# Weight slots freed by halves, a wait ahead of the second weight group, and three steps of the front placed anew

## The chip, the cores and the metric

One core of a Trainium2 chip runs the whole program. The metric is the device time of one execution in microseconds, the median of several runs. A profile of one execution stands beside it.

## The reference, cut to what matters

One layer of an encoder on 1024 tokens of width 1024, all in float32. `modulate` is an RMS norm with a scale and a shift that come from the vector `c`; the shift and scale of the first one are the first 2048 columns of `mod`.

```python
mod = silu(c) @ ada_w + ada_b
sh1, sc1, g1, sh2, sc2, g2 = split(mod, 6)
h = modulate(x, norm1_g, sh1, sc1)
u = h @ w_in
...
mixed = concat(conv_mixer(...), chunk_attention(...)) @ w_out
x = x + g1 * mixed
h2 = modulate(x, norm2_g, sh2, sc2)
x = x + g2 * moe(h2, router_w, router_b, w1, b1, w2, b2)
```

`moe` sends each token to its top 4 of 32 experts. An expert computes `u = xs @ w1 + b1`, clamps, forms `glu * sigmoid(1.702 * glu) * (lin + 1)`, and multiplies by `w2` (1024 x 1024) with `b2`; `w1` is 1024 x 2048. The results are weighted by the gates and summed per token.

## The kernel before, in words

Each engine has its own hand-written program, and semaphores order them. SP issues most transfers, in the order of its program: an instruction that waits holds all transfers behind it.

**The front.** SP loads x in two pieces (L382), the first 2048 columns of `ada_w` in four pieces of 2 MB (`ada_first`, L385, two k-tiles each) and the first chunk of `w_in` in two halves (`stage`, L388), in this order. ScalarE takes the sum of squares of each row of x and a root (L961 to L964). VectorE builds the modulation sum `ada_acc` in eight steps of 128 x 2048 (`ada_step`, L1187 to L1203): step n waits for its piece of `ada_first` and for step n-1. After steps 0 and 1 it takes the reciprocal of the root (L1214) and scales the eight tiles of x (L1217, semaphore `s_xn`), and then does steps 2 to 7. TensorE transposes the scaled x tile by tile (L597); after the second of these rounds it sums `ada_acc` over the partitions, 16 small products (L604, 32 instructions), once `s_adastep` tells that all eight steps are done. VectorE adds the bias (`mod_col`, L1222 to L1224). Then eight rounds follow, one for each k-tile: ScalarE writes `h_full` (L973) and its rounded copy `op_hi` (L976), VectorE the rest, `op_lo` (L1227, `s_hlo`). ScalarE may write `h_full` of round k only after VectorE's `op_lo` of round k-2.

A weight chunk is split in the same way: `write_hi` on ScalarE (L316), `write_lo` on VectorE and on POOL (L322, called through `lo_part`, L1174 and L504), each for its own k-tiles (`V_KT`, `P_KT`); VectorE's share is a piece of three k-tiles and a piece of one. VectorE does the split of chunk 0 right after step 7 (L1220). SP reloads a half of `stage` with the next chunk when VectorE and POOL have both split it (`load_chunk`, L394 to L399), and loads `near_bias` after that (L406). The projection products (L578) wait for the whole of `op_hi` and `op_lo` and for the split of their chunk.

**The expert passes.** After routing, a loop of 33 passes runs on every engine, each pass one expert with n blocks of 64 rows (n is 1 to 6; a short pass with n = 1 stands after each of the longer ones until the last passes, which have n = 2). The tokens of an expert are gathered from HBM by POOL (L530, `xg`) in tiles of 128 rows, one pass ahead, transposed by TensorE (`turn_x`, L841, semaphore `x_ps`, two increments a tile) and copied by ScalarE (`xT`, L1121). The gathers of the first pass come before the loop.

A pass has three steps (L903, L914, L926): two with halves of `w1` and one with `w2`, each a product of 8 k-tiles for every block (`products`, L885, 32 instructions of L896). The product's last instruction raises `m_done`. VectorE adds the bias and frees the bank (`add_bias`, L1599, `m_free`); TensorE may run two blocks ahead of it (`room`, L899). The weights have three slots `wt[0..2]`, one for each step. SP's program in a pass is: weights(0), weights(1), biases(0), weights(2), biases(1), biases(2) (L481 to L486). `weights(s)` first waits until the whole step s of the pass before is done:

```python
def weights(s):
    sp.wait_ge(m_done, w0 + n_p * (s + 1) + 1)
    for h in range(2):
        kt = slice(HK * h, HK * h + HK)
```

The two halves h are the k-tiles 0 to 3 and 4 to 7, with a semaphore of their own, and each is two transfers of 1 MB (steps 0 and 1) or one of 2 MB (step 2).

Of the kernel before, what the change touches and what calls it, by code (L numbers as in the profile page):

```python
# [80 lines left out]
def layer(nc, x, c, ada_w, ada_b, norm1_g, w_in, conv_w, conv_b, ln_g, ln_b, q_g, k_g, rel_bias, w_out,  # L81
          norm2_g, router_w, router_b, w1, b1, w2, b2, consts, rel_ext, mod_dram, h2_dram, out):
    with ExitStack() as ctx:
# [13 lines left out]
        def sem(name):  # L97
            return ctx.enter_context(nc.semaphore(name))
# [143 lines left out]
        def bank(i):  # L242
            return pair[i // 2][:, i % 2 * CW:(i % 2 + 1) * CW]
# [11 lines left out]
        s_xroot, s_xn = sem("s_xroot"), sem("s_xn")  # L255
        s_adastep, s_modp, s_modc, s_modr, s_modst = (sem(n) for n in ("s_adastep", "s_modp", "s_modc", "s_modr", "s_modst"))
        s_modfree = sem("s_modfree")
        s_xT, s_hfull, s_hhi, s_hlo = sem("s_xT"), sem("s_hfull"), sem("s_hhi"), sem("s_hlo")
        s_tile, s_tfree = sem("s_tile"), sem("s_tfree")
        s_gsig, s_uz = sem("s_gsig"), sem("s_uz")  # L260
# [14 lines left out]
            sem(n) for n in ("s_nm", "s_gex", "s_mk", "s_rk", "s_cn", "s_cv", "s_pf", "s_sl", "s_tb", "s_tab", "s_iota"))  # L275

        m_done = sem("m_done")
        m_free = sem("m_free")
        glu_ok, sig_ok, act_ok = sem("glu_ok"), sem("sig_ok"), sem("act_ok")
        aT_ps, aT_ok = sem("aT_ps"), sem("aT_ok")  # L280
# [35 lines left out]
        def write_hi(act, C):  # L316
            for h in range(2):
                tiles = slice(HK * h, HK * h + HK)
                act.wait_ge(s_stage[h], 16 * (C + 1))
                act.activation(w_hi[C % 2][:, tiles, :], stage[:, tiles, :], ACT.Copy).then_inc(s_hi, 1)  # L320
# [51 lines left out]
        def _(sp):  # L372
# [77 lines left out]
            with sp.Fori(0, ps.count) as p:  # L450
                ex = sp.value_load(tab[0:1, bass.ds(p + 1, 1)], min_val=0, max_val=E - 1)
                n, n2, B = ps.begin(p)
                n_p, w0 = ps.n_p, ps.w0

                def weights(s):
                    sp.wait_ge(m_done, w0 + n_p * (s + 1) + 1)
                    for h in range(2):
                        kt = slice(HK * h, HK * h + HK)
                        if s < 2:
                            for g in range(2):  # L460
                                sp.dma_start(wt[s][:, kt, g * CW:(g + 1) * CW],  # L461
                                             w1_v[bass.ds(ex, 1), :, kt, g, s * CW:(s + 1) * CW].rearrange("e p k n -> (e p) k n")
                                             ).then_inc(s_wt[s][h], 16)
                        else:
                            sp.dma_start(wt[s][:, kt, :], w2_v[bass.ds(ex, 1), :, kt, :].rearrange("e p k n -> (e p) k n")
                                         ).then_inc(s_wt[s][h], 16)

                def biases(s):
                    sp.wait_ge(m_free, w0 + n_p * (s + 1) + 2)
                    for h in range(2):  # L470
                        rows = slice(h * HB, (h + 1) * HB)
                        if s < 2:
                            for g in range(2):
                                lo = g * D + s * CW + h * SQ
                                sp.dma_start(bias[s][rows, g * SQ:(g + 1) * SQ], b1[bass.ds(ex, 1), lo:lo + SQ].to_broadcast([HB, SQ])
                                             ).then_inc(s_bias[s], 16)
                        else:
                            sp.dma_start(bias[s][rows, :], b2[bass.ds(ex, 1), h * CW:(h + 1) * CW].to_broadcast([HB, CW])
                                         ).then_inc(s_bias[s], 16)

                weights(0)  # L481
                weights(1)
                biases(0)
                weights(2)
                biases(1)
                biases(2)  # L486
                ps.end()
# [77 lines left out]
        def _(pe):  # L565
# [25 lines left out]
            for k in range(KT):  # L591
                if k == 0:
                    pe.wait_ge(s_xn, TT)
                if k >= 2:
                    pe.wait_ge(s_hfull, k - 1)
                for i in range(TT):
                    last = pe.transpose(pair[k % 2][:, i * P:(i + 1) * P], x_rows[:, i, k * P:(k + 1) * P], ident)  # L597
                last.then_inc(s_xT, 1)
                if k == 1:

                    pe.wait_ge(s_adastep, KT)
                    pe.wait_ge(s_cols, 1)
                    for j in range(16):
                        last = pe.matmul(bank(6)[:, j:j + 1], ada_acc[:, j * P:(j + 1) * P], ones[:, 0:1], start=True, stop=True)  # L604
                    last.then_inc(s_modp, 1)

# [219 lines left out]
            for r, col in enumerate((5, 1, 4)):  # L826
                pe.matmul(bank(4)[0:1, r * TABW:(r + 1) * TABW], cand[:, col:col + 1], sel[:], start=True, stop=True)
            pe.matmul(bank(4)[0:1, 3 * TABW:3 * TABW + 2], ones[0:CAND, 0:1], cand[:, 0:2], start=True, stop=True).then_inc(m_done, 1)
            pe.matmul(bank(5)[:, 0:TABW], base_rep[:], sel[:], start=True, stop=True).then_inc(s_tb, 1)


# [35 lines left out]
            with pe.Fori(0, ps.count) as p:  # L867
# [17 lines left out]
                def products(s, b, kts):  # L885
# [10 lines left out]
                            last = pe.matmul(dst[g * HB:(g + 1) * HB, :], lhs, w_k, start=(k == 0), stop=(k == KT - 1))  # L896
                    return last

                def room(s, b):  # L899

                    pe.wait_ge(m_free, B * NS + n * s + (b + 1))

                def first_step(b):  # L903
                    room(0, b)
                    if b % 2 == 0:
                        pe.wait_ge(x_ok, M * 2 + (b + 2))
                    products(0, b, range(KT)).then_inc(m_done, 1)
                    if b == 0:
                        pe.wait_ge(x_ok, (M + m) * 2)
                        for c in range(MAXB):  # L910
                            with pe.If(n2 > 2 * c):
                                find(c, M + m + c)

                def second_step(b):  # L914
                    room(1, b)
                    products(1, b, range(KT)).then_inc(m_done, 1)
                    if b == 0:
                        pe.wait_ge(dup_go, p + 1)
                    if b % 2 == 0:
                        turn_acts(0, b)  # L920
                    if b == 0:
                        for h in range(2):
                            last = pe.matmul(bank(7)[:, 16 + 2 * MAXB * h:16 + 2 * MAXB * (h + 1)], twice[:, h, :], s_mid[:].rearrange("p b v -> p (b v)"), start=True, stop=True)
                        last.then_inc(dup_ps, 1)

                def third_step(b):  # L926
                    room(2, b)
                    if b % 2 == 0:
                        pe.wait_ge(aT_ok, B * 2 + (b + 2))
                        products(2, b, range(HK))  # L930
                        turn_acts(1, b)
                        if b == 0:
                            pe.wait_ge(idx_all, p + 2)
                            pe.wait_ge(g_in, (M + m + m2) * 16)
                            with pe.If(n2 > 0):
                                turn_x(0, M + m)
                        pe.wait_ge(aT_ok, B * 2 + n + (b + 2))
                        products(2, b, range(HK, KT)).then_inc(m_done, 1)
                    else:
                        pe.wait_ge(aT_ok, B * 2 + n + (b + 2))  # L940
                        products(2, b, range(KT)).then_inc(m_done, 1)
                    if b == 0:
                        for c in range(1, MAXB):
                            with pe.If(n2 > 2 * c):
                                turn_x(c, M + m + c)
# [10 lines left out]
        def _(act):  # L956
# [5 lines left out]
                act.drain()  # L962
            act.drain()
            act.activation(stat[:, 8:16], stat[:, 0:8], ACT.Sqrt, bias=eps_col, scale=1.0 / D).then_inc(s_xroot, 1)  # L964
            write_hi(act, 0)


# [205 lines left out]
        def _(ve):  # L1173
            def lo_part(C):  # L1174
                before_trunk_split(ve, C)
                write_lo(ve, C, V_KT, s_lo)
# [34 lines left out]
            ada_step(0)  # L1211
            ada_step(1)
            ve.wait_ge(s_xroot, 1)
            ve.reciprocal(stat[:, 0:8], stat[:, 8:16])  # L1214
            ve.drain()
            for i in range(TT):
                ve.tensor_scalar(x_rows[:, i, :], x_rows[:, i, :], stat[:, i:i + 1], None, ALU.mult).then_inc(s_xn, 1)  # L1217
            for n in range(2, 8):
                ada_step(n)
            lo_part(0)  # L1220
            ve.wait_ge(s_modp, 1)
            ve.tensor_tensor(mod_col[:], bank(6)[:, 0:16], cols[:, V_ADA:V_ADA + 16], ALU.add)  # L1222
            ve.drain()
# [1 line left out]
            for k in range(KT):  # L1225
                ve.wait_ge(s_hhi, k + 1)
                ve.tensor_tensor(op_lo[:, k, :], h_full[k % 2][:], op_hi[:, k, :].bitcast(F32), ALU.subtract).then_inc(s_hlo, 1)  # L1227
            ve.wait_ge(s_hlo, KT)
            ve.memset(uT[:, :, 0:KC - 1], 0.0)

# [447 lines left out]
```

## Time and profile before

| what | us |
|---|---|
| median of 3 runs | 2654.76 |
| lowest and highest run | 2654.12, 2658.82 |
| the profiled execution | 2654.48 |
| its span in the trace | 2652.7 |

The span runs from the first to the last instruction of the program in the trace; the rest of the profiled execution's time lies around it. PE is TensorE, PEld its weight loads, DVE is VectorE, ACT is ScalarE, POOL is GpSimd, and SP issues transfers. A q behind an engine's name is its sequencer (branches, waits, issues). L12 is line 12 of the kernel before. An arrow `<-` in a tile's name points from what is written to what is read; in a list of waits it points to what ended the wait. A transfer's landing is given as microseconds from its issue.

### The profile page before, as it was taken

Reading aid. Unit: us, or ns where it says so; the run is one execution under the profiler, and the core shown is the slowest. Engines: PE = TensorE matmul, PEld = TensorE weight load, DVE = VectorE, ACT = ScalarE, POOL = GpSimd, SP = SyncE. Lnnn points to the kernel's source line nnn. Section 1 sums busy time; section 2 is a strip of 40 time slices with the busy share of each in tenths; the row PEclk is TensorE's granted clock in tenths of the full one; section 3 lists DMA queues with packets and bytes.
Section 4 is the critical chain, followed back from the end, with each engine's and each line's share of the span. In section 5 each row is a group of like instructions: output and inputs, shape, how many; then the busy total and the mean of one; then the engine's idle time right before and its main releaser. Section 6 shows DMA issues by size and latency. Waiting matters only on the chain.

```text
span 2652.7 us, 38338 instructions
## 1 busy us (share of the span) xinstructions
PE 2436.1 (92%) x11831; PEld 1115.5 (42%) x11832; DVE 1054.4 (40%) x2394; ACT 400.6 (15%) x839; POOL 231.3 (9%) x171
## 2 busy tenths in 40 slices
PE   2799978897799999999899999999999999999998
PEld 2567745577333333333333333333333333333332
DVE  5449989665223232232322332332232332332332
ACT  4202145522010001010010000001001001001000
POOL 1201100000001010100101010010110110110100
PEclk9899969997799999999999999999999999999999
DMA  7441010033636467484937685959989979989994
GB/s 274 159 148 43 32 38 1 25 118 98 234 135 218 173 191 267 115 280 141 312 131 231 229 292 163 335 178 322 302 266 323 309 259 325 303 261 319 315 313 144
DMA packets 246618, 551.89 MB, mean 208 GB/s; under 512 B 15528, under 2 KB 42116, under 8 KB 243499
## 3 DMA queue, kind: packets, MB, share of 16 engines
q1 hardware_dynamic: 224908, 485.47, 51.8%
q0 software_dynamic: 21664, 65.82, 10.1%
q8 instruction: 28, 0.46, 0.1%
q14 instruction: 18, 0.14, 0.0%
HBM read 521.06 MB, written 30.18 MB: 208 GB/s over the span
## 4 chain that ended last, share of the span: by engine, by line
PE 74%; DVE 9%; issue 5%; DMA 4%; DVEq 3%; SPq 3%; ACT 2%; POOL 0%; POOLq 0%; ACTq 0%
PE pair L896 57%; PE pair L578 8%; DVE acc L1285 2%; PE pair L877 2%; SPq L461 2%; PE pair L848 2%; DMA xg<-h_dram,g_idx 1%; PE pair L838 1%; DVE ada_acc L1202 1%; DVE onehot L1561 1%; DVEq L1558 1%; DMA bias<-in_exp_b 1%; DMA ada_first<-in_ada_w 1%; PE pair L685 1%; PE pair L699 1%
## 5 line engine op out<-in xcount | busy, mean ns | idle before, releaser
L896 PE MATMUL pair<-wt,xT 128*64 128x512 f32 x5184 | 1169.8, 609 | 28.7 <-issue 20.6
L896 PEld LDWEIGHTS pair<-wt,xT 128*64 128x64 f32 x5184 | 380.0, 140 | 756.0 <-issue 749.8
L1605 DVE TENSOR_TENSOR ut<-pair,bias 128x512 f32<-128x512 f32 x243 | 168.0, 691 | 1180.4 <-PE pair L896 1068.3
L896 PE MATMUL pair<-wt,aT 128*64 128x512 f32 x2592 | 574.5, 595 | 10.0 <-ACT aT L1136 10.0
L896 PEld LDWEIGHTS pair<-wt,aT 128*64 128x64 f32 x2592 | 179.9, 137 | 349.7 <-issue 337.6
L551 POOL DMA_INDIRECT out<-yst,s_cur x81 | 127.4, 1573 | 1395.1 <-DVE yst L1620 1383.5
L1146 ACT ACTIVATE sg<-ut 128x256 f32<-128x256 f32 x162 | 67.4, 416 | 983.5 <-DVE ut L1610 980.7
L1136 ACT ACTIVATE aT<-pair 128x256 f32<-128x256 f32 x162 | 55.8, 382 | 705.7 <-PE pair L877 705.7
L1285 DVE SCALAR_TENSOR_TENSOR acc<-uT,taps,acc 128x1024 f32<-128x1024 f32 x116 | 154.9, 1335 | 1.8
L578 PE MATMUL pair<-w_hi,op_hi 128*128 128x512 f32 x320 | 129.9, 406 | 6.0 <-ACT op_hi L1078 4.7
L578 PE MATMUL pair<-w_hi,op_lo 128*128 128x512 f32 x320 | 126.9, 397 | 0.0
L578 PE MATMUL pair<-w_lo,op_hi 128*128 128x512 f32 x320 | 126.7, 396 | 0.0
L530 POOL DMA_INDIRECT xg<-h_dram,g_idx x52 | 51.1, 982 | 484.1 <-DVE s_nxt L1574 461.6
L1616 DVE TENSOR_TENSOR act_r<-ut,sg 128x256 f32<-128x256 f32 x162 | 68.9, 425 | 24.4 <-issue 10.4
L838 PE MATMUL pair<-rhs,onehot 128*128 128x4 f32 x416 | 58.7, 264 | 20.1 <-DVE onehot L1561 19.8
L325 POOL TENSOR_TENSOR w_lo<-stage,w_hi 128x512 fp32r<-128x512 f32 (+1 forms) x14 | 42.3, 3030 | 382.0 <-ACT w_hi L320 382.0
L838 PEld LDWEIGHTS pair<-rhs,onehot 128*128 128x128 f32 x416 | 54.4, 205 | 48.6 <-DVE onehot L1561 37.3
L1613 DVE SCALAR_TENSOR_TENSOR ut<-ut 128x256 f32<-128x256 f32 x162 | 68.9, 425 | 12.7
L848 PE MATMUL pair<-cst,xg 128*128 128x128 f32 x416 | 57.3, 283 | 16.8 <-DMA xg<-h_dram,g_idx 15.6
L578 PEld LDWEIGHTS pair<-w_hi,op_hi 128*128 128x128 f32 x320 | 61.6, 193 | 20.5 <-ACT op_hi L1078 5.1
L877 PEld LDWEIGHTS pair<-cst,act_r 128*128 128x128 f32 x324 | 33.6, 140 | 84.3 <-issue 84.3
L1121 ACT ACTIVATE xT<-pair 128x512 f32<-128x512 f32 x104 | 56.8, 595 | 77.3 <-PE pair L848 76.7
(233 smaller groups left out, 1781.5 us busy)
## 6 DMA issues: line engine op xcount, KB each, us to landing
wt<-in_exp_w SPq DMA_DIRECT2D x264, 1024.0 KB, 12.0
wt<-in_exp_w SPq DMA_DIRECT2D x66, 2048.0 KB, 9.4
bias<-in_exp_b SPq DMA_DIRECT2D x264, 64.0 KB, 9.8
ada<-in_ada_w POOLq DMA_DIRECT2D x16, 1024.0 KB, 5.3
stage<-in_w_in SPq DMA_DIRECT2D x10, 1024.0 KB, 7.2
bias<-in_exp_b SPq DMA_DIRECT2D x66, 128.0 KB
ada_first<-in_ada_w SPq DMA_DIRECT2D x4, 2048.0 KB, 23.9
x_rows<-in_x SPq DMA_DIRECT2D x2, 2048.0 KB, 11.5
```

The source lines that it names most:

```text
L551: pool.indirect_dma_start(out_half, bass.IndirectOffsetOnAxis(ap=s_cur[:, b // 2, b % 2:b % 2 + 1], axis=0), yst[b][:], None, compute_op=A ...
L578: last = pe.matmul(dst, u(k), v(k), start=start and k == kts[0] and i == 0, stop=stop and k == kts[-1] and i == 2)
L838: last = pe.matmul(dst[:, 4 * b:4 * b + 4], onehot[b][:, t, :], rhs[:, t, :], start=(t == 0), stop=(t == TT - 1))
L848: last = pe.transpose(bank((7, 2)[half])[:, k * P:(k + 1) * P], xg[b][:, col:col + P], ident)
L877: last = pe.transpose(bank(5 + b % 2)[:, k * P:(k + 1) * P], act_r[b][:, k * P:(k + 1) * P], ident)
L896: last = pe.matmul(dst[g * HB:(g + 1) * HB, :], lhs, w_k, start=(k == 0), stop=(k == KT - 1))
L1121: act.activation(xT[b][:, 4 * half:4 * half + 4, :], bank((7, 2)[half]).rearrange("p (k n) -> p k n", n=P), ACT.Copy).then_inc(x_ok, 1)
L1146: act.activation(sg[:], ut[:, 0:SQ], ACT.Sigmoid, scale=ALPHA).then_inc(sig_ok, 1)
L1285: ve.scalar_tensor_tensor(dst, src, w_tap, acc[:], ALU.mult, ALU.add).then_inc(s_dve, 1)
L1605: ve.tensor_tensor(ut[:], u_bank(s, b), bias[s][:], ALU.add).then_inc(m_free, 1)
L1613: ve.scalar_tensor_tensor(ut[:, SQ:], ut[:, SQ:], 1.0, ut[:, 0:SQ], ALU.add, ALU.mult)
L1616: ve.tensor_tensor(act_r[b][:], ut[:, SQ:], sg[:], ALU.mult).then_inc(act_ok, 1)
```

## The change

Five edits. (1) `weights(s)` waits for each half of a slot by itself: the first half for a new semaphore `m_half`, which every product raises after its k-tiles 0 to 3, the second half for `m_done` as before. (2) In each pass SP waits for `x_ps >= 2` between weights(0) and weights(1); from the second pass on that holds already. (3) The eight scalings of x go from VectorE to ScalarE, ahead of the split of chunk 0. (4) Step 7 of the modulation sum is two instructions of 1024 columns, and TensorE's first eight column sums wait for the first of them alone. (5) VectorE's split of chunk 0 goes from behind step 7 into the loop of `op_lo`, one piece after round 0 and one after round 2.

```diff
                 def weights(s):
-                    sp.wait_ge(m_done, w0 + n_p * (s + 1) + 1)
                     for h in range(2):
+                        if h:
+                            sp.wait_ge(m_done, w0 + n_p * (s + 1) + 1)
+                        else:
+                            sp.wait_ge(m_half, w0 + n_p * (s + 1) + 1)
                         kt = slice(HK * h, HK * h + HK)
...
                 weights(0)
+                sp.wait_ge(x_ps, 2)
                 weights(1)
...
-                    pe.wait_ge(s_adastep, KT)
+                    pe.wait_ge(s_adahalf, 1)
                     pe.wait_ge(s_cols, 1)
                     for j in range(16):
+                        if j == 8:
+                            pe.wait_ge(s_adastep, KT)
                         last = pe.matmul(bank(6)[:, j:j + 1], ada_acc[:, j * P:(j + 1) * P], ones[:, 0:1], start=True, stop=True)
...
+            pe.sem_inc(m_half, 1)
...
+                def both_halves(s, b):
+
+                    products(s, b, range(HK)).then_inc(m_half, 1)
+                    products(s, b, range(HK, KT)).then_inc(m_done, 1)
...
-                    products(0, b, range(KT)).then_inc(m_done, 1)
+                    both_halves(0, b)
...
-                    products(1, b, range(KT)).then_inc(m_done, 1)
+                    both_halves(1, b)
...
-                        products(2, b, range(HK))
+                        products(2, b, range(HK)).then_inc(m_half, 1)
...
-                        products(2, b, range(KT)).then_inc(m_done, 1)
+                        both_halves(2, b)
...
             act.activation(stat[:, 8:16], stat[:, 0:8], ACT.Sqrt, bias=eps_col, scale=1.0 / D).then_inc(s_xroot, 1)
+            act.wait_ge(s_xinv, 1)
+            for i in range(TT):
+                act.activation(x_rows[:, i, :], x_rows[:, i, :], ACT.Copy, scale=stat[:, i:i + 1]).then_inc(s_xn, 1)
             write_hi(act, 0)
...
-            ve.reciprocal(stat[:, 0:8], stat[:, 8:16])
-            ve.drain()
-            for i in range(TT):
-                ve.tensor_scalar(x_rows[:, i, :], x_rows[:, i, :], stat[:, i:i + 1], None, ALU.mult).then_inc(s_xn, 1)
-            for n in range(2, 8):
+            ve.reciprocal(stat[:, 0:8], stat[:, 8:16]).then_inc(s_xinv, 1)
+            for n in range(2, 7):
                 ada_step(n)
-            lo_part(0)
+            ve.wait_ge(s_ada_first[3], 16)
+            ve.wait_ge(s_adastep, 7)
+            for cols_h, done in ((slice(0, 1024), s_adahalf), (slice(1024, 2048), s_adastep)):
+                ve.scalar_tensor_tensor(ada_acc[:, cols_h], ada_first[:, 7, cols_h], c_act[:, 15:16], ada_acc[:, cols_h],
+                                        ALU.mult, ALU.add).then_inc(done, 1)
...
                 ve.tensor_tensor(op_lo[:, k, :], h_full[k % 2][:], op_hi[:, k, :].bitcast(F32), ALU.subtract).then_inc(s_hlo, 1)
+                if k in (0, 2):
+                    ve.wait_ge(s_hi, halves(0, k // 2))
+                    cut = V_KT[k // 2]
+                    ve.tensor_tensor(w_lo[0][:, cut, :], stage[:, cut, :], w_hi[0][:, cut, :].bitcast(F32), ALU.subtract).then_inc(s_lo, 1)
```

## Rows read from the trace of the kernel before

**Rows 1.** The page: engine table of the span, and chain that ended last by engine

```profile
PE 2436.1 (92%) x11831; PEld 1115.5 (42%) x11832; DVE 1054.4 (40%) x2394; ACT 400.6 (15%) x839; POOL 231.3 (9%) x171
...
PE 74%; DVE 9%; issue 5%; DMA 4%; DVEq 3%; SPq 3%; ACT 2%; POOL 0%; POOLq 0%; ACTq 0%
```

**Rows 2.** Chain that ended last, 0 to 80 us: start us, us, what

```profile
5.26 17.75 DMA ada_first<-in_ada_w
...
24.44 2.35 DVE ada_acc L1202
...
27.65 4.72 DVE x_rows L1217 x7
...
34.73 2.36 DVE ada_acc L1202
...
44.56 3.18 DVE ada_acc L1202
47.78 7.00 PE pair L604 x32
...
74.22 5.83 PE pair L578 x14
```

**Rows 3.** DMA issues at 5.74, 7.30 and 9.67 us: KB, us to landing

```profile
ada_first<-in_ada_w SPq DMA_DIRECT2D x1, 2048.0 KB, 22.2
...
ada_first<-in_ada_w SPq DMA_DIRECT2D x1, 2048.0 KB, 25.6
...
ada_first<-in_ada_w SPq DMA_DIRECT2D x1, 2048.0 KB, 28.2
```

**Rows 4.** Timeline of the front by engine: start, us, instruction, idle before and releaser

```profile
32.43 3.67 PE L597 MATMUL pair<-cst,x_rows 128*128 128x128 f32 x16 [23.99 <-DVE x_rows L1217]
...
42.65 8.37 POOL L325 TENSOR_TENSOR w_lo<-stage,w_hi 128x512 fp32r<-128x512 f32 x2 [42.16 <-ACT w_hi L320]
...
47.65 5.59 DVE L325 TENSOR_TENSOR w_lo<-stage,w_hi 128x1536 fp32r<-128x1536 f32 x2
...
56.57 1.06 ACT L976 ACTIVATE op_hi<-h_full 128x1024 fp32r<-128x1024 f32 x1
...
59.84 1.23 DVE L1227 TENSOR_TENSOR op_lo<-h_full,op_hi 128x1024 fp32r<-128x1024 f32 x1 [0.95 <-ACT op_hi L976]
...
88.42 2.35 DVE L325 TENSOR_TENSOR w_lo<-stage,w_hi 128x1536 fp32r<-128x1536 f32 x2
```

**Rows 5.** Start of the passes: wt issue of 669.91; chain and timeline; xg of 2382; page's biases

```profile
wt<-in_exp_w SPq DMA_DIRECT2D x1, 1024.0 KB, 16.1
...
676.81 9.41 DMA xg<-h_dram,g_idx
...
685.61 4.34 SPq L475 DMA_DIRECT2D bias<-in_exp_b  x4
...
688.27 0.60 ACT L1121 ACTIVATE xT<-pair 128x512 f32<-128x512 f32 x1 [0.26 <-PE pair L848]
...
692.88 7.09 PE pair L896 x32
...
xg<-h_dram,g_idx POOLq DMA_INDIRECT x1, 7.3
...
bias<-in_exp_b SPq DMA_DIRECT2D x264, 64.0 KB, 9.8
```

**Rows 6.** Waits of TensorE, 640 to 2653 us: us in total, times, longest

```profile
PE pair L848 <- DMA xg<-h_dram,g_idx: 15.6, 5, 11.7
...
PE pair L896 <- DVE ut L1605: 1.8, 2, 1.1
```

**Rows 7.** Chain that ended last, products of the expert passes

```profile
860.81 8.79 PE pair L896 x32
870.58 34.48 PE pair L896 x160
...
2182.75 10.04 PE pair L896 x32
```

More of the change, by code:

```diff
@@ L257, in layer @@
         s_modfree = sem("s_modfree")
+        s_xinv, s_adahalf = sem("s_xinv"), sem("s_adahalf")
         s_xT, s_hfull, s_hhi, s_hlo = sem("s_xT"), sem("s_hfull"), sem("s_hhi"), sem("s_hlo")
@@ L277, in layer @@
         m_done = sem("m_done")
+        m_half = sem("m_half")
         m_free = sem("m_free")
```

## The prediction

> **What bounds the kernel now.** I read the page's engine table and chain first [rows 1]: TensorE is busy 92% of the span and carries 74% of the chain that ends last. Only two things can move the end: work that TensorE waits for, and the length of its own work. The kernel has an attention front and then the expert passes.
>
> The chain of waits over the first 80 us shows what TensorE waits for in the front [rows 2]. It runs through the first transfer of ada_w, VectorE's step 1 (L1202), VectorE's scaling of x (L1217), steps 2 to 7 of the modulation sum, TensorE's column sums (L604), and eight rounds that make the split operand, to the first projection product at 74.22. The reader is to see the scaling standing between step 1 and step 2. The DMA view gives the landings of the other three pieces of ada_w [rows 3]: 5.74+22.2 = 27.9, 7.30+25.6 = 32.9 and 9.67+28.2 = 37.9 us. Step 2 begins at about 32.3, 4.4 us after its data. In the timeline [rows 4], POOL's split of the first weight chunk (42.65 to 51.0) lies beside VectorE's last step, which takes 3.18 in place of 2.36 [rows 2], and beside VectorE's own split, 5.59 for the two pieces that take 2.35 later.
>
> In the expert passes the view of waits is read for TensorE: it waits for gathers (xg) 15.6 us in all, of which 11.7 is the first one, and for the bias addition (ut) 1.8 us in two places [rows 6]. No row names a weight transfer as what TensorE waited for. That is the main thing: the slots that this change hands back earlier are not what ends a wait.
>
> **The front, step by step.** Eight scalings leave VectorE. Step 1 ends at 26.8 [rows 2], the reciprocal takes 0.2 more, and step 2 now waits for its data at 27.9. Steps are 2.46 apart ((44.56-34.73)/4, [rows 2]): 2 at 28.0, 3 at 30.5, 4 at 33.0 (data 32.9), 5 at 35.4, 6 at 38.0 (data 37.9), 7 at 40.4. Step 7 is now two halves; a half of 1024 columns I price at 1.25, between half of 2.36 and the 1.23 of a two-input operation of that size plus a little [rows 2, 4]. The first half ends at 41.7, and TensorE starts its sums there, not at 47.78: **6.0 us earlier**. The second half ends at 42.95; TensorE needs it after half of 7.00, at 45.2 [rows 2]. It begins before POOL's 42.65, so POOL's split is a small cost at most; were it caught behind POOL's first piece it would still end near 45. Without that cover the two halves would cost up to 1 us, so the front gives 4.9 to 6.1, and I take 6.0.
>
> ScalarE's eight scalings cost 1.06 each by its copy of the same size [rows 4], 27.0 to 35.5. They hide behind steps 2 to 7: TensorE needs the scaled x for 16 transposes of 3.67 in all [rows 4], so they may end as late as 41.7-3.7 = 38.0, or 1.38 each. Behind them on ScalarE's queue is the split of w_in, whose data land later (POOL's split, which follows it, starts at 42.65 [rows 4]): nothing is delayed. The Trainium skill ("ScalarE: Activation LUTs", Rules for kernel authors) says that multiplications belong on VectorE and not on ScalarE; by it the move would be a loss of about 3 us (8 x 1.06 against 8 x 4.72/7) if x were on the path, and in these rows it isn't.
>
> The weight split (two VectorE pieces, 2.35 without POOL [rows 4]) goes into rounds 0 and 2 of the operand loop. VectorE is idle 0.95 of each round [rows 4]; the large piece, about 1.75, pushes the next op_lo back by 0.8, and ScalarE asks for that one only a round later, so this costs 0 to 0.2. The reload of `stage` on SP's queue waits for the split: its first half goes out about 2 us later than now, its second about 5 us later, with near_bias behind them; the next chunk is needed when ScalarE ends the rounds, now about 68, and a half lands in some 7 us, so 58+7 = 65 is in time. All later work of the front follows these events and moves along.
>
> **The first gathers.** SP now waits for the first two half transposes of x before the second weight group, with all biases queued behind it; DMAs of group 0 go out as before. The last gather lands 9.41 after its issue, at 686.2, and the last DMA of group 0 lands at 669.91+16.1 = 686.0 [rows 5]: nearly all that ran beside the gathers was group 0, which stays. So the gain is at least nothing; at most it is 9.4-7.3 = 2.1, the gather with a lighter queue [rows 5]. I take **0.5**, near the first end, for that reason. The Trainium skill ("DMA: Bandwidth & Descriptors", Queues, rings and completion order) has each DMA engine take turns between queues with work; by that the gathers already get their turns, and the gain would be the last half microsecond alone. The cost: SP goes on at about 688.2, when ScalarE takes the second half [rows 5]; four weight issues (some 2 us), four bias issues (4.34) and a landing of 9.8 end at about 704.5 [rows 5]. Now they land at 685.61+4.34+9.8 = 699.8, just ahead of the product's end at 700.0. VectorE's first bias addition is thus up to 5 us late, but TensorE has two more blocks to go: it needs the freed bank at 692.88+7.09+1+7.1 = 708. Cost 0; without that cover it would be 4.5.
>
> **Half slots.** The first half of a weight slot is asked for half a product (3.5 us, [rows 5]) earlier. Where a short pass makes the transfers a solid train, weights and the biases behind them land up to 3.5 earlier. TensorE's two waits for the bias addition, 1.8 in all [rows 6], go; bounds 0 and 1.8, and I take **1.8**, since the longest is 1.1. For the rest the gain is nothing: TensorE waits for gathers (3.9 us after the first, [rows 6]) whose transfers share with an equally full queue as before. The added wait on SP in each pass is met at once after the first. Each of the 243 products gets one more semaphore increment on an instruction that is there already. The four increments inside the 160 instructions of [rows 7] cost nothing: 34.48 for five products, less than five times 7.09.
>
> **The sum.** 6.0+0.5+1.8 = 8.3 us off the profiled 2654.48 (span 2652.7 and 1.8 around it) gives 2646.2; the median of the runs stands 0.28 higher, so **2646.4**. The unknown on both sides is TensorE's clock. A product that takes 7.09 takes 8.79 or 10.04 at the start of short passes [rows 5, 7], where the granted clock falls to its lower level (1.2 of 2.4 GHz) after the waits for the row finding. There are some 15 such products; two of them going from one length to the other is 2.5 us, and I allow 3 each way.
>
> **The rivals.**
> *Clock.* All passes start some 8 us earlier, and the low stretches fall anew. Against a large effect: they would have to go the same way. For: the excess differs from 1.7 to 3.0 for like products. With four products lengthened, +5: 2651.5. Chance 0.18.
> *Scaling late.* If ScalarE needed 1.9 per tile it would end at 42.2, TensorE's sums begin at 45.9, and the gain of the front be 1.9: 2650.6. The point is 1.38; the row of 1.06 speaks against. Chance 0.06. The Trainium skill's rule on ScalarE, named above, points this way.
> *Gate.* Biases of the first pass land after 708, and TensorE stands at its third block; 3 us late gives 2649.4. Chance 0.03.
> *Slower: increments inside products.* If TensorE pauses d at each added increment, 243 d comes on top: it decides from 34 ns (8.3/243), and over 56 ns the kernel is slower by more than 0.2%; at 100 ns, 2670.7. Against it stands [rows 7]; for it, that an increment halfway through a sum into one bank isn't among these rows. Chance 0.04.
> *Gathers freed.* The waits for gathers go as well, for the transfers have moved ahead of them: 3.9 more, 2642.5. Against: the queue stays full. Chance 0.08.
> *Front not shortened* (the change does not do what it says: another event before the sums ends last): 2652.5. Against it is that no other engine's work reaches 41.7 in the chain. Chance 0.03.
>
> **The numbers.** The forecast has 0.58. A measurement of this kernel can tell about 0.2%, 5.3 us: faster means below 2649.5. Forecast (nearly all of it), gathers freed, and a part of the others give 0.70; clock, late scaling, gate and front 0.25; increments and a bad clock 0.05. The range adds the bounds: 4.9 to 6.1, 0 to 1.8, 0 to 2.1 and 3 either way, 1.9 to 13 us off: 2641.5 to 2653.
>
> **What would show it.** Right: no scaling between steps 1 and 2; column sums at about 41.7; first projection product near 68.3; last gather near 685.7; no PE wait for the bias addition; expert products still 7.09 and five in 34.5. Wrong: transposes of x ending after 41.7; a start of the products with a gap at each half; a wait for weights or biases in the first pass; or slowed products of another total.

## The result, and the profile after

The changed kernel takes **2636.35 us** (median of 6 runs, 2629.5 to 2638.07) where the kernel before takes 2656.24 (6 runs, 2653.6 to 2660.53): ratio 0.9919, 95% interval 0.9904 to 0.9934, or 17.5 to 25.5 us less. The direction was forecast, the size was not: 8.3 us off and a range that ended at 2641.5. The profiled execution took 2636.74, its span 2634.9, against 2654.48 and 2652.7.

The page after, engine table and chain by engine, against [rows 1]:

```profile
PE 2431.0 (92%) x11831; PEld 1113.5 (42%) x11832; DVE 1045.1 (40%) x2387; ACT 409.4 (16%) x847; POOL 227.8 (9%) x171
...
PE 78%; DVE 8%; issue 4%; DMA 3%; DVEq 3%; ACT 2%; SPq 0%; POOL 0%; POOLq 0%; ACTq 0%
```

TensorE's work is the same and its share of the chain is larger. What left the chain is SP's sequencer: 3% before, 0% after. The argument ahead had that 3% on show [rows 1] and made nothing of it.

The chain of waits, 0 to 80 us, against [rows 2] (start us, us, what; the last transfer of ada_w, step 7's first half at L1237, column sums at L612, first projection product at L584):

```profile
10.49 28.18 DMA ada_first<-in_ada_w
38.70 2.36 DVE ada_acc L1219
...
41.16 1.29 DVE ada_acc L1237
...
42.49 7.00 PE pair L612 x32
...
68.93 11.24 PE pair L584 x41
```

No scaling of x stands in this chain any more. The sums begin 5.29 us earlier, the first projection product 5.3, the first expert product 6.76 (686.12 against 692.88, [rows 5]).

Waits of TensorE, 640 to 2653 us, against [rows 6] (us in total, times, longest):

```profile
PE pair L847 <- DVE onehot L1583: 17.6, 22, 8.4
PE pair L857 <- DMA xg<-h_dram,g_idx: 13.7, 5, 11.4
```

No row for the bias addition is left. The first wait for gathers is 11.4 where it was 11.7; the others, from 697 us on, fell from 3.9 to 2.3.

So the front gave 6.8 us and the expert passes, unexpectedly, 11 more. Here is where those 11 lie in the profiled pair. The 243 products, each from its first instruction to its last with the waits inside it, take 6.6 us less (1827.0 to 1820.4); what stands between them takes 4.5 less (121.5 to 117.1). Between the products, the waits for the bias addition fall from 1.8 to 0 and those in the row findings (TensorE on VectorE's `onehot`) from 11.4 to 9.2, idle time with no wait on show (`issue`) grows by 1.2, and the rest is work that got shorter. Inside the products lie the waits for gathers, 3.9 to 2.3: TensorE transposes the gathered rows between the two halves of a product of step 2.

To compare runs I add up what each product longer than 7.3 us takes beyond 7.06. This **excess** falls from 111.9 to 105.7. It holds other work inside step 2, the slowed products of the short passes, and the gathers' waits too, so it must not be added to them; without them it is 108.0 and 103.4.

### The profile page after: what moved, and what is told of

It is laid out like the page before. It is cut to its first block, busy times and chain, and to the rows that moved or that the text cites. A ratio compares the mean times of both kernels' runs of the same rounds, so it can differ in the third digit from the quotient of the medians.

```text
span 2634.9 us, 38339 instructions
## 1 busy us (share of the span) xinstructions
PE 2431.0 (92%) x11831; PEld 1113.5 (42%) x11832; DVE 1045.1 (40%) x2387; ACT 409.4 (16%) x847; POOL 227.8 (9%) x171
## 4 chain that ended last, share of the span: by engine, by line
PE 78%; DVE 8%; issue 4%; DMA 3%; DVEq 3%; ACT 2%; SPq 0%; POOL 0%; POOLq 0%; ACTq 0%
PE pair L905 59%; PE pair L584 9%; PE pair L886 2%; PE pair L857 2%; DMA xg<-h_dram,g_idx 2%; DVE acc L1307 2%; PE pair L847 1%; DMA ada_first<-in_ada_w 1%; DVE onehot L1583 1%; PE pair L693 1%; DVEq L1580 1%; PE pair L707 1%; PE pair L798 1%; DVE ut L1627 1%; PE pair L720 1%
## 5 line engine op out<-in xcount | busy, mean ns | idle before, releaser
L905 PE MATMUL pair<-wt,xT 128*64 128x512 f32 x5184 | 1164.7, 607 | 27.7 <-issue 21.8
L584 PE MATMUL pair<-w_hi,op_hi 128*128 128x512 f32 x320 | 129.8, 406 | 6.3 <-ACT op_hi L1095 4.7
L584 PE MATMUL pair<-w_lo,op_hi 128*128 128x512 f32 x320 | 126.8, 396 | 0.0
L584 PE MATMUL pair<-w_hi,op_lo 128*128 128x512 f32 x320 | 126.7, 396 | 0.0
L584 PEld LDWEIGHTS pair<-w_hi,op_hi 128*128 128x128 f32 x320 | 61.5, 192 | 20.8 <-ACT op_hi L1095 5.1
```

Of the source, the lines that this page charges most:

```text
L584: last = pe.matmul(dst, u(k), v(k), start=start and k == kts[0] and i == 0, stop=stop and k == kts[-1] and i == 2)
```

## The experiments

The last four columns are read from one profile each: TensorE's waits from 697 us on (702 for e7) for the bias addition, for gathers and in the row findings, and the excess (which holds the gathers' waits). Ratios are against the runs of before on the same chip.

| run | what it is | median us | ratio, 95% interval | bias | gathers | findings | excess |
|---|---|---|---|---|---|---|---|
| before | | 2656.24 | | 1.8 | 3.9 | 11.4 | 111.9 |
| after | | 2636.35 | 0.9919 (0.9904 to 0.9934) | 0 | 2.3 | 9.2 | 105.7 |
| e1 | before + front (edits 3 to 5) | 2646.55 | 0.9952 (0.9936 to 0.9967) | 4.4 | 6.7 | 9.2 | 112.5 |
| e2 | before + half slots | 2646.78 | 0.9959 (0.9944 to 0.9975) | 0 | 1.2 | 11.5 | 103.7 |
| e3 | before + gate | 2657.36 | 0.9994 (0.9982 to 1.0006) | 6.7 | 6.3 | 11.7 | 109.5 |
| e4 | after, whole slots | 2648.28 | 0.9960 (0.9945 to 0.9974) | 2.2 | 4.5 | 9.2 | 112.3 |
| e5 | after + 8 drains, VectorE | 2641.26 | 0.9932 (0.9917 to 0.9948) | 0 | 1.1 | 11.6 | 108.0 |
| e6 | before, biases first | 2650.62 | 0.9963 (0.9951 to 0.9975) | 0 | 4.8 | 11.7 | 110.4 |
| e7 | before, half the weight bytes (results wrong) | 2647.69, one run | | 0 | 0 | 11.7 | 107.6 |
| e8 | after, halves of slots 0 and 1 only | 2647.20 | 0.9959 (0.9945 to 0.9973) | 4.6 | 5.2 | 9.3 | 110.6 |
| e9 | after, halves of slot 2 only | 2634.64 | 0.9910 (0.9895 to 0.9925) | 0 | 1.0 | 9.2 | 102.9 |
| e10 | after, slot 2 by quarters | 2630.17 | 0.9899 (0.9884 to 0.9914) | 0 | 1.8 | 8.6 | 100.9 |
| e11 | after + 4 drains, VectorE | 2642.70 | 0.9942 (0.9924 to 0.9960) | 0 | 1.8 | 11.6 | 107.6 |
| e12 | after once more | 2637.53 | 0.9923 (0.9909 to 0.9937) | 0 | 1.1 | 9.2 | 102.6 |

**One part at a time.** e1 is the kernel before with edits 3, 4 and 5 of the diff, e2 with edit 1, e3 with edit 2:

```diff
                 weights(0)
+                sp.wait_ge(x_ps, 2)
                 weights(1)
```

> Edits 3, 4 and 5 alone, on the kernel before. Half-slot theory (the further gain of some 11 us in the expert passes belongs to the earlier weights): the front gives its 6.8 us and the passes nothing, 6 to 8 us faster than before (ratio about 0.9974). Shift theory (the slowed products of the short passes change because every pass starts 7 us earlier, whatever moved it): 12 to 16 us faster. First expert product about 6.5 us earlier by both.

> Edit 1 alone. Half-slot theory: 10 to 14 us faster than before, the last product of the trace some 11 us earlier while the first expert product stays where it was (within 0.5). Shift theory: nothing before the passes moves, so only the waits for the bias addition go and part of those for gathers: 2 to 5 us faster.

> Edit 2 alone. By the trace of after, where the first gathers landed at most 0.3 us sooner: 0 to 1 us faster, within what can be told from no change. If the gate had a part in the gain of the passes: over 3 us faster.

The front took off 8.8 to 17 us and the half slots 6.6 to 14.9; the gate did nothing that can be told. The first expert product came 6.42 earlier in e1 and 2.3 later in e2 (695.15): e2's gain lies in the passes alone, as the half-slot theory has it. The shift theory fails on that. But e1 beat the half-slot theory's 6 to 8 as well, which left something of the front's edits to be found in the passes: the findings' waits, 9.2 in place of 11.4.

**Whole slots again.** e4 is the changed kernel with the wait as it was, the added increments of TensorE still there:

```diff
                 def weights(s):
+                    sp.wait_ge(m_done, w0 + n_p * (s + 1) + 1)
                     for h in range(2):
-                        if h:
-                            sp.wait_ge(m_done, w0 + n_p * (s + 1) + 1)
-                        else:
-                            sp.wait_ge(m_half, w0 + n_p * (s + 1) + 1)
                         kt = slice(HK * h, HK * h + HK)
```

> The changed kernel with both halves of a slot waiting for the whole product again; the added increments of TensorE stay. Half-slot theory: 10 to 14 us slower than the changed kernel, so 6 to 9 faster than before. Shift theory: 2 to 5 slower than the changed kernel, 15 to 18 faster than before. If the added increments cost anything, it comes out slower than the front alone by that.

It stands 11.9 us above the changed kernel by the medians and 10.9 by the ratios, inside 10 to 14. The intervals of e1 and e4 overlap, so the increments cost nothing that can be told.

**Where the findings' 2.3 us come from.** e5 and e11 put drains where VectorE waits for data anyway:

```diff
+            for _ in range(8):
+                ve.drain()
             ada_step(0)
             ada_step(1)
```

> The changed kernel with eight drains put into VectorE's program of the front, ahead of step 0, where it waits for data; its pass loop then begins at the same instruction number as before (the scalings had made it eight shorter). Placement theory (TensorE's waits in the row findings fell from 11.4 to 9.2 us because VectorE's loop stands elsewhere in its program): they are back at 11.4 to 11.7, 27 or 28 times, and the n=2 passes at 45.55; 2 to 3 us slower than the changed kernel, about 2639. Rival (they fell because something else of the change reached the passes): they stay at 9.2, time unchanged, 2636. Either way the products' excess over 7.06 us, 105.7 in the one profile of after, is again 103 to 107 if half slots set it, and 109 to 112 if it was luck.

> The changed kernel with four drains, not eight, in VectorE's program of the front. Placement theory: the pause of 0.12 us stands at another instruction of VectorE's loop; TensorE's waits in the row findings come out at 9.2 or 11.5 us, or at another value, according to whether it lies ahead of the row findings. Nothing else moves.

VectorE's start of a finding, in the timeline of the changed kernel (start us, us, engine, line, operation; in brackets the idle time before):

```profile
2448.93 0.17 DVE L1574 CAST rhs<-gate_et 128x8 fp32r x1
2449.17 0.17 DVE L1576 TENSOR_TENSOR rhs<-gate_et,rhs 128x8 fp32r<-128x8 f32 x1
```

and the same two instructions with eight drains ahead of the loop (e5):

```profile
2455.82 0.17 DVE L1576 CAST rhs<-gate_et 128x8 fp32r x1
2456.18 0.17 DVE L1578 TENSOR_TENSOR rhs<-gate_et,rhs 128x8 fp32r<-128x8 f32 x1 [0.20 <-issue]
```

The second instruction starts 0.24 us after the first in one and 0.36 in the other. Nothing else differs between the two but how many instructions stand ahead of the loop. TensorE waits for what follows: 21 waits of 9.2 us in all become 28 of 11.6. An n=2 pass takes 45.43 us in the changed kernel and 45.55 in the kernel before. The placement theory holds. In the traces VectorE's sequencer passes 1013 instructions ahead of its loop in the kernel before, 1005 in the changed kernel, 1013 in e5 and 1009 in e11. The waits are 8.6 to 9.3 in the seven traces with 1005 and 11.4 to 11.7 in the seven others: four drains bring the pause back as well as eight do. Why these places differ is open, and the 2.3 us is read from traces: the interval of e5 overlaps that of the changed kernel, that of e11 the one of e12. (The excess of e5, 108.0, lies between the two bands that its expectation set, and decides nothing.)

**What the half slots free.** Three rivals to "more lead for all weights": biases in front, fewer bytes, slots 0 and 1 alone. e6:

```diff
                 weights(0)
+                biases(0)
                 weights(1)
-                biases(0)
+                biases(1)
                 weights(2)
-                biases(1)
                 biases(2)
```

> The kernel before with each step's biases issued right behind its own weights. Queue theory (biases land late because they stand behind the second weight group): the waits for the bias addition go (1.8 to 6.7 us in the four profiles with whole slots), those for gathers stay at 4 to 7; 2 to 5 us faster than before. Train theory (the short passes are held at the pace of the weight transfers, and a wait taken away at one place comes back at the next): a new wait of TensorE for weights or longer gather waits, within 1.5 us of before.

e7 loads 8 columns per group of the second half of each slot. It leaves out the reload of the rest, which is loaded once, ahead of the loop; its results are wrong, and only its trace is used:

```diff
                             for g in range(2):
-                                sp.dma_start(wt[s][:, kt, g * CW:(g + 1) * CW],
...
+                                wide = 8 if h else CW
+                                sp.dma_start(wt[s][:, kt, g * CW:g * CW + wide],
...
```

> The kernel before, whole slots, but of k-tiles 4 to 7 of each slot only 8 columns per group are loaded anew in each pass (they are loaded once, from expert 0, ahead of the passes, which puts some 20 us there). Half of the weight bytes are gone and the handing back is as before. Train theory: no wait for the bias addition and under 1 us for gathers, as with half slots or better. If only the order of handing back counts: waits of 4 us or more remain. Clock: if the slowed products depend on these waits, their excess over 7.06 falls to 103 to 107 or below; if it is luck, it may lie anywhere from 103 to 113.

e8 and e9 are the changed kernel with one condition edited (e9 has `s < 2`):

```diff
-                        if h:
+                        if h or s == 2:
                             sp.wait_ge(m_done, w0 + n_p * (s + 1) + 1)
```

> The changed kernel with half slots for steps 0 and 1 alone; slot 2 is handed back whole. If the bias waits (behind weights(1)) are the larger part: over two thirds of the half slots' 12 us remain, 2636 to 2640. If each slot gives its third: 2640. If slot 2, whose transfers stand ahead of the gathers that TensorE waits for, gives most: 2643 to 2648.

> The changed kernel with the half slot for step 2 alone; slots 0 and 1 are handed back whole. Start-of-train theory (the transfers of a short pass run back to back from the end of the pass before, so only what lets the first of them, slot 2's, start earlier moves anything): as the changed kernel, 2635 to 2639, waits for the bias addition 0 and for gathers 1 to 2.5 us after the first. If the halves of slots 0 and 1 have a part of their own: 2640 or more, with waits for the bias addition.

e6: with whole slots and biases in front, the bias waits are gone and the gathers' stay (4.8), as the queue theory has it, and no wait came in their place: the train theory's "comes back at the next" is wrong for the biases. The gain, 6.6 to 13 us, is larger than the 2 to 5 expected, and why is open; it cannot be told from that of the half slots alone (e2, 6.6 to 14.9). e7: with half the bytes both kinds of wait are gone though slots are handed back whole, so the transfers' time is what these waits are made of. e8 and e9 decide the rest. With halves for slots 0 and 1 alone, everything is as with whole slots (bias 4.6, gathers 5.2). With halves for **slot 2 alone**, everything is as in the changed kernel.

SP's timeline shows why. Around one short pass (n=1, then n=4) in e8, whose first product begins at 1412.90 (start us, us for the group, line; L470 is slot 2 of this pass, L466 slots 0 and 1 of the next, L480 biases):

```profile
1413.24 0.94 SPq L470 DMA_DIRECT2D wt<-in_exp_w  x2
1414.43 2.46 SPq L480 DMA_DIRECT2D bias<-in_exp_b  x4
1417.14 1.12 SPq L483 DMA_DIRECT2D bias<-in_exp_b  x2
1421.15 22.46 SPq L466 DMA_DIRECT2D wt<-in_exp_w  x8
1443.87 5.63 SPq L480 DMA_DIRECT2D bias<-in_exp_b  x4
```

The same pass in e9, first product at 1411.47:

```profile
1407.32 4.87 SPq L470 DMA_DIRECT2D wt<-in_exp_w  x2
1412.44 2.44 SPq L480 DMA_DIRECT2D bias<-in_exp_b  x4
1415.13 1.12 SPq L483 DMA_DIRECT2D bias<-in_exp_b  x2
1419.15 18.72 SPq L466 DMA_DIRECT2D wt<-in_exp_w  x8
1438.13 4.34 SPq L480 DMA_DIRECT2D bias<-in_exp_b  x4
```

Read the second number of the L466 rows. In e8 SP waits for no product there: the eight issues of 1 MB take 21.0 of the 22.46 us themselves, 2.6 on average. SP itself is held at them while enough is under way. With room, the two issues of 2 MB each of slot 2 take 0.94 together (L470 in e8). So in a short pass SP and the transfers run as one train, and the biases can't be issued before all of it is. The 18.72 of e9 is made otherwise. This is the one wait of SP for TensorE in that stretch, 1419 to 1438 us (us in total, times, longest):

```profile
SPq L466 <- PE pair L905: 6.4, 1, 6.4
```

There SP waits for the whole product of step 1, whose slot it fills next, and its eight issues take 10.9 in place of 21.0.

Slot 2's first half is what opens this train. In e9 it goes out 4.15 us ahead of the pass instead of 0.34 behind its start, and the biases go out 26.7 us after the start of the pass instead of 31.0. Halves of slots 0 and 1 change nothing in that. SP comes to slot 0 only 7.68 us after the start of the pass, in e9 and in the changed kernel alike (2.9 us after its last bias), when the half of the first product (3.5 us) has long been done. Slot 1's half does let SP go on earlier: its first load for slot 1 goes out 14.0 us after the start in the changed kernel and 19.2 in e9. But SP is then held the longer at its issues, and the biases go out 26.6 and 26.7 after the start: the train decides. In the nine short passes from 1400 us on they go out after 30.2 to 31.6 us in e8 and after 26.3 to 27.7 in e9 and in the changed kernel.

The gathers gain by the same opening. In the short passes they are issued 13.0 to 13.3 us after the start in every trace. From issue to landing they take 8.4 to 8.7 us (medians of 30) in the six traces with slot 2 whole and all weights loaded, 7.75 to 7.78 in the seven with slot 2 in parts, and 6.0 in e7. The DMA view, 1400 to 1470 us in 40 slices of 1.75 us (busy tenths of the DMA engines), shows the opening; e8 first:

```profile
DMA  0560056059999999999999999999999999999999
```

then e9:

```profile
DMA  3800769999999999999999999999999999999000
```

The biases' landing, behind these weights on the same queue, fits: 64 KB need 9.1 us in the changed kernel and 6.6 in e7. The Trainium skill ("DMA: Bandwidth & Descriptors", Queues, rings and completion order) says that each DMA engine takes the descriptors of a queue in ring order; these two medians agree.

**Quarters.** e10 hands slot 2 back by quarters:

```diff
+                def weights_2():
+                    for q in range(4):
+                        if q < 3:
+                            sp.wait_ge((m_quar, m_half, m_done)[q], w0 + n_p * 3 + 1)
+                        kt = slice(2 * q, 2 * q + 2)
...
```

> The changed kernel with slot 2 handed back by quarters (two k-tiles each, the first after a quarter of the product, some 1.8 us ahead of the half). Start-of-train theory: the gathers' waits (1.1 to 2.3 us with halves) fall to 0.5 or less, and products slowed to 9.6 to 10.1 at the start of the passes with five blocks come to 8.5 to 8.8; 1 to 4 us faster than the changed kernel. Rival (what is left of the gathers' waits is the gather's own time from issue to landing): same time as the changed kernel, the waits stay.

> The changed kernel once more, on the chip of the three runs above, for a second profile of it. Column sums at 42.3 to 42.7, waits in the row findings 9.2 us, none for the bias addition, 1 to 2.5 us for gathers after the first, excess of the slowed products 103 to 108 us; time 2633 to 2639.

e10 has the lowest median of all, 2630.17 (four runs, 2629.88 to 2633.3), 4.5 to 7.4 us below e9 and e12 of the same chip. Its interval overlaps theirs and that of the changed kernel, so it beats the kernel before, and its lead over halves is not settled. Its reason isn't the one expected: the gathers' waits did not fall to 0.5 (1.8, 3 times), and the gathers take as long as with halves (7.75), though in the short pass shown above SP's eight issues after slot 2 take 12.1 us in place of 15.9 in the changed kernel. TensorE's waits for `aT` fell from 10.0 to 7.3, which I can't explain. e12 repeats the changed kernel: in its marks as expected, but for the column sums at 43.21, half a microsecond late, and an excess of 102.6, just under its band.

## Why the prediction missed, step by step

**The front was right.** Forecast 6.0 for the column sums. The profiled pair shows 5.29; over the five traces with the old front (47.78 to 49.15, mean 48.5) and the nine with the new one (42.31 to 43.32, mean 42.7) it is 5.8. The kernel before had been profiled at the early end. ScalarE's scaling took 1.05 per tile (8.43 for eight, below) where 1.06 was forecast and 1.38 decided. The Trainium skill's rule on ScalarE ("ScalarE: Activation LUTs", Rules for kernel authors) is borne out in price (VectorE took 0.67) and did not matter here. Step 7's halves took 1.29 against 1.25. The *Scaling late* and *Front not shortened* rivals fall.

Scaling of x in ScalarE's timeline, changed kernel, 27 to 37 us (start us, us for the eight):

```profile
27.67 8.43 ACT L981 ACTIVATE x_rows<-x_rows,stat 128x1024 f32<-128x1024 f32 x8 [2.44 <-DVE stat L1231]
```

**The gate was right in being near nothing:** 0.5 forecast, 0.3 on the first wait, and a ratio of 0.9994 in e3. The *Gate* rival falls: no wait for weights or biases came into the first pass.

**The step that failed is the half slots.** It was priced at 1.8, within 0 to 1.8, with "for the rest the gain is nothing" because the gathers' transfers share with an equally full queue. Three errors lie in that.
- The sentence "the slots that this change hands back earlier are not what ends a wait" was read off the names in the view of waits. A wait for `ut` or `xg` names the last link. Behind the waits for `ut` stood a bias that SP could not issue, held by eight weight issues (e6, e7, e8, e9); behind those for `xg` stood gathers that ran beside the weights (8.4 to 8.7 us, and 6.0 with half the bytes).
- The queue was not equally full. It was empty for stretches just before a short pass (the zeros of e8's DMA row), and slot 2's first half used that time: the gathers landed some 0.9 us sooner, and their waits fell with the biases'.
- The size came from one execution. That profile has 5.7 us of such waits; the other four with slot 2 whole and the biases where they were (e1, e3, e4, e8) have 6.7 to 13.0. The mean of the five is 9.3, that of the seven with slot 2 in parts and all weights loaded is 1.5. The term was 7.8 us, not 1.8.

**The clock term, ±3, was taken as independent, and that is doubtful.** The excess is 109.5 to 112.5 in the six traces with slot 2 whole and all weights loaded, and 100.9 to 108.0 in the seven with it in parts. More than half of that difference is the gathers' waits inside the products. Without them the two groups overlap, 103.2 to 108.0 and 99.1 to 106.9, and the means, of the same five and the seven, are 106.0 and 103.0: 3.0 us, as much as the term allowed. (The row of 8.79 in [rows 7], which the prediction puts at the start of a short pass, is the first product of a pass with five blocks.)

A part of these 3.0 goes with the gathers. In 14 traces (56 places) I set the longest pause of TensorE ahead of transposing gathered rows in a short pass beside the first product of the pass with five blocks that follows. Up to 0.6 us of pause (33 places), the product takes 8.5 to 8.8 each time. After a longer one (23 places) it takes 9.6 to 10.1 in 17, 8.5 to 8.8 in 4 and 7.1 in 2. Two such products and a full-speed one in the changed kernel (window; us, busy of the engines, then the granted clock, DMA share, GB/s):

```profile
1002.02:1011.90 9.88, 9.88 (x33) 2.92 (x33) 1.40 (x2) 0.00 (x0) 0.00 (x0) 0.71 1.06 368
1151.27:1160.00 8.73, 8.73 (x34) 2.75 (x34) 1.42 (x3) 0.00 (x0) 0.00 (x0) 0.82 1.06 348
1011.90:1019.00 7.10, 7.10 (x39) 3.09 (x40) 2.93 (x12) 0.42 (x1) 0.97 (x1) 1.00 1.05 361
```

The first came after a pause of 0.69, the second after one of 0.59; their granted clock is a mean over the levels of 1.2 and 2.4 GHz. So a shorter gather wait tends to be paid out twice; that it is the cause is not shown, as no run changes the pause alone. These four products make 1.2 of the 3.0. The slowed products inside the short passes scatter, and e7 has 107.6 without any wait: what else moved them is open.

**Not in the prediction at all:** VectorE's loop standing eight instructions earlier, 2.3 us (e5, e11).

**The other rivals.** *Clock* went the other way. *Gathers freed* (0.08) had the mechanism, with too low a price: 2642.5. *Increments inside products* falls with e4, and with the first pass of five blocks, which takes 111.96 us in both kernels.

The sum from the traces: 6.4 for the first expert product (mean of four with the old front and all weights, nine with the new), 2.3, 7.8, and 3.0 for the slowed products are 19.5, against 17.5 to 25.5 measured. The last of these is the least sure.

## What to carry to other kernels

Before pricing an earlier release at the waits it names, look at how long the issuing engine is held at each transfer. Issues of 2.6 us where 0.4 is usual mean a train; in these passes the only release that counted was the one that opens it. Take the issues one by one, as a group's time can hold a wait for another engine. Look also at what stands behind the train: small loads moved ahead of it gained about as much here (e6). Take the size of a wait that varies from several profiles, of the kernel or of variants that leave it alone, and before adding two measures see whether one lies inside the other.

## What the runs showed of the hardware that was not expected

SP is held while it issues: 0.94 us for two transfers of 2 MB with room ahead of them, 21.0 for eight of 1 MB in a row (e8). A pause of 0.12 us in VectorE's loop comes and goes with the number of instructions ahead of it (eight fewer: gone; four or eight drains in their place: back). A product of 7.06 us takes 8.5 to 8.8 at the start of the passes with five blocks, and mostly 9.6 to 10.1 where TensorE had paused over 0.6 us before it.
